# PEER layers: V sums in groups of four on 32-column tiles of TensorE, a ring of eight V buffers, two banks pairs for the token-major copy, and an earlier first dot

### What is the reference?

```python
def one_block(xb):                       # xb: 128 tokens x 1024
    q = (xb @ w_q).reshape(128, 8, 2, 128)
    s = jnp.einsum('thpd,phkd->thpk', q, keys)
    vals, idx = lax.top_k(s, 16)
    cand = (vals[:, :, 0, :, None] + vals[:, :, 1, None, :]).reshape(128, 8, 256)
    cidx = (idx[:, :, 0, :, None] * 128 + idx[:, :, 1, None, :]).reshape(128, 8, 256)
    top_s, pos = lax.top_k(cand, 16)
    e = jnp.take_along_axis(cidx, pos, axis=-1)
    g = jax.nn.softmax(top_s, axis=-1)
    ue, ve = jnp.take(u, e, axis=0), jnp.take(v, e, axis=0)
    act = jax.nn.gelu(jnp.einsum('thkd,td->thk', ue, xb))
    return jnp.einsum('thk,thkd->td', g * act, ve)
```

### Which lines change?

The gather of V for one slot index now brings, on each group of 32 partitions, rows of four choices of 32 tokens: expert numbers are moved between partitions by 16 small matmuls (`move_experts`), and so are the weights (`move_weights`). Four gathers make a group, and TensorE sums a group with eight matmuls of 128x32 weights, each quarter of the accumulator's partitions by its own. The weights are spread into 32-wide blocks by one VectorE operation a head (`spread_weights`), where ScalarE made sixteen 128x128 diagonals. `V_RING` goes from 4 to 8, with its signals in fours, and `LAG` from 20 to 24. `f_tok` has two homes in PSUM, taken in turn by tiles. The accumulator is copied out by ScalarE in the next tile's first head. At the start only head 0 is chosen ahead of the dots; the choices of heads 1 and 2 go two steps behind each dot of head 0. The second half of layer 1's norm moves from the start into heads 1 to 4. The loops over tiles are unrolled, and the constant tables are split, the ones of the odd layer being loaded there. The sums are the same apart from their order.

```diff
 SLOTS = PH * TOPK
+GROUPS = SLOTS // 4
 PIECE_J = 4
 PIECES = 2 * N_MOD * KT // PIECE_J
 MOD_RING = 2
-U_RING, V_RING = 8, 4
-LAG = 20
+U_RING, V_RING = 8, 8
+QUADS = 4
+QROWS = P // QUADS
+LAG = 24
 NEG = -3.0e38
...
             u_rows = psb("u_rows", [P, U_RING, D])
-            v_rows, _ = view(weights, peer_free, V_RING, D)
-            diag = psb("diag", [P, TOPK, P])
+            v_low, _ = view(weights, peer_free, 4, D)
+            v_high = psb("v_rows", [P, V_RING - 4, D])
+            v_rows = [v_low[:, r] for r in range(4)] + [v_high[:, r] for r in range(V_RING - 4)]
...
-            f_tok = ps[:, 0:2, :].rearrange("p a b -> p (a b)")
-            acc = ps[:, 2:4, :]
-            q_ps, s_ps = ps[:, 4, 0:2 * P], ps[:, 5, 0:2 * NK]
+            f_tok = [ps[:, 2 * b:2 * b + 2, :].rearrange("p a b -> p (a b)") for b in range(2)]
+            acc = ps[:, 4:6, :]
+            q_ps, s_ps = ps[:, 7, 0:2 * P], ps[:, 7, 2 * P:2 * P + 2 * NK]
+            moved_ps = ps[:, 6, 0:TOPK]
             dve_steps = psem("dve_steps")
-            norm = late and peer_norm(layer, late, 6)
-            next_norm = ahead and ahead(4)
+            norm = late and peer_norm(layer, late, 2)
+            next_norm = ahead and ahead(1)
...
                     def gather_v(t, s):
-                        pool.wait_ge(v_added, t * SLOTS + (s + 1 + SLOTS - V_RING))
+
+                        at = s % 4 * 4 + s % TOPK // 4
+                        if s % TOPK == 0:
+                            pool.wait_ge(experts_moved, t * PH + s // TOPK + 1)
+                            pool.sem_inc(turn, 1)
+                        pool.wait_ge(v_added, (t + 1) * GROUPS + (s - V_RING) // 4 + 1)
                         pool.sem_inc(turn, 1)
                         pool.indirect_dma_start(
-                            out=v_rows[:, s % V_RING, :], out_offset=None, in_=peer_v[layer],
+                            out=v_rows[s % V_RING], out_offset=None, in_=peer_v[layer],
                             in_offset=bass.IndirectOffsetOnAxis(
-                                ap=expert[:, s // TOPK, s % TOPK:s % TOPK + 1], axis=0)
+                                ap=expert_q[:, s // TOPK, at:at + 1], axis=0)
                         ).then_inc(v_landed[s % V_RING], 16)
 
...
-                        tile(t, True)
-                    tile(tiles - 1, False)
+                    for t in range(tiles):
+                        tile(t, t < tiles - 1)
...
+                    def keep_sum(t):
+
+                        act.wait_ge(v_added, (t + 2) * GROUPS)
+                        at = uT[:, :, tokens_of(t)]
+                        for half in range(2):
+                            last = act.activation(at[:, 4 * half:4 * half + 4, :],
+                                                  acc[:, half].rearrange("p (a b) -> p a b", a=4), ACT.Copy)
+                        last.then_inc(sum_taken, 1)
...
-                            for k in range(TOPK):
-                                s = j * TOPK + k
-                                if k == 0:
-                                    act.wait_ge(weight_ready, t * PH + (j + 1))
-                                if k == 3 and (j < 4 or more):
-                                    take_q(t * PH + (j + 4))
-                                if k == 0 and (j < 6 or more):
-                                    soften(t * PH + (j + 2), j % 2)
-                                if k == 6 and (j < 4 or more):
-                                    take_scores(t * PH + (j + 4), (j + 4) % PH)
-                                if next_norm and not more and (j, k) == (6, 0):
-
-                                    act.wait_ge(y_added, 2 * next_norm.tokens // P)
-                                    next_norm.act_squares(act)
-                                if next_norm and not more and (j, k) == (7, 8):
-                                    next_norm.act_root(act)
-                                act.wait_ge(v_added, t * SLOTS + (s + 1 + SLOTS - TOPK))
-                                act.activation(diag[:, k], ident, ACT.Copy,
-                                               scale=weight[:, j, k:k + 1]).then_inc(diag_ready, 1)
+                            if j < 6 or more:
+                                soften(t * PH + (j + 2), j % 2)
+                            if norm and t == 0 and j == 3:
+                                norm.act_root(act)
+                                norm.act_affine(act, [slice(0, norm.tokens)],
+                                                lambda d, _: gain[:, layer, 1, d, 1:2],
+                                                lambda d, _: modc[:, layer, 3, d, 1:2])
+                            if j == 0 and t > 0:
+                                keep_sum(t - 1)
+                            if j < 4 or more:
+                                take_q(t * PH + (j + 4))
+                                take_scores(t * PH + (j + 4), (j + 4) % PH)
+                            if norm and t == 0 and j == 1:
+                                norm.act_squares(act)
...
+                            chain(dve.scalar_tensor_tensor(out=expert_f[:, h % 2], in0=picked[:, 0],
+                                                           scalar=float(NK), in1=picked[:, 1], op0=ALU.mult,
+                                                           op1=ALU.add))
+                            dve.tensor_copy(expert[:, h], expert_f[:, h % 2]).then_inc(expert_ready, 1)
+
+                    def keep_experts(n, h):
+
+                        dve.wait_ge(experts_out, n + 1)
+                        dve.tensor_copy(expert_q[:, h], moved_ps).then_inc(experts_moved, 1)
+
+                    def spread_weights(t, j):
+
+                        dve.wait_ge(weights_out, t * PH + j + 1)
+                        if t * PH + j >= 2:
+                            dve.wait_ge(v_added, GROUPS + (t * PH + j - 1) * TOPK // 4)
+                        full = [P, TOPK, QROWS]
+                        dve.tensor_tensor(diag[:, j % 2], moved_ps.unsqueeze(2).to_broadcast(full),
+                                          col("eye").unsqueeze(1).to_broadcast(full),
+                                          ALU.mult).then_inc(diag_ready, 1)
...
+                                if k == 4 and t * PH + j > 0:
+                                    spread_weights(*divmod(t * PH + j - 1, PH))
+                                if k == 7 and t * PH + j > 0 and (j < 7 or more):
+                                    keep_experts(t * PH + j + 1, (j + 1) % PH)
+                                if t * PH + j == 0 and k in (1, 10):
+                                    keep_experts(k // 10, k // 10)
+                                if norm and t == 0 and (j, k) == (3, 8):
+                                    norm.dve_mean(dve)
+                                if norm and t == 0 and (j, k) == (4, 2):
+                                    norm.dve_scale(dve, norm_steps)
...
-                                if j < 6 or more:
+                                if t * PH + j == 0:
+                                    for i in (2 * k, 2 * k + 1):
+                                        choice(chain, i % TOPK, 1 + i // TOPK, 1 + i // TOPK)
+                                elif j < 6 or more:
                                     choice(chain, k, t * PH + (j + 2), (j + 2) % PH)
...
                     chain = Steps(dve, own)
-                    for n in range(2):
-                        for k in range(TOPK):
-                            choice(chain, k, n, n, behind=n > 0)
-                        if n == 0 and norm:
-                            norm.dve_mean(dve)
+                    for k in range(TOPK):
+                        choice(chain, k, 0, 0, behind=False)
                     norm_steps = Steps(dve, dve_steps)
-                    if norm:
-                        norm.dve_scale(dve, norm_steps)
-                    with dve.Fori(0, tiles - 1) as t:
+                    for t in range(tiles):
                         dve.sem_clear(own)
-                        tile(Steps(dve, own), t, True)
-                    dve.sem_clear(own)
-                    tile(Steps(dve, own), tiles - 1, False)
+                        tile(Steps(dve, own), t, t < tiles - 1)
+                    spread_weights(tiles - 1, PH - 1)
...
                     def tile(t, more):
                         for j in range(PH):
-                            for k in range(TOPK):
-                                if not more and k == 8 and j < 2 * tiles - 2:
+                            move_weights(t, j)
+                            if j < 6 or more:
+                                move_experts(t * PH + (j + 2), t * PH + j + 1)
+                            if next_norm and not more and j == 6:
+                                next_norm.pe_sums(pe, ones[:])
+                            for g in range(4):
+                                if not more and g == 2 and j < 2 * tiles - 2:
```

(140 more changed lines are left out.)

60 lines of the change are left out of this document (25 added, 35 removed).

### What did one profiled run look like?

The page is one execution under the profiler, slowest core; times in us unless marked ns, Lnnn a source line. Parts: engine busy times, 40 slices in busy tenths (PEclk is TensorE's granted clock), DMA queues, the critical chain, the costliest instruction groups (busy, mean ns, idle before and its releaser), DMA issues. The chain is left out here.

```text
span 2868.5 us, 26803 instructions
## 1 busy us (share of the span) xinstructions
PE 2306.9 (80%) x7296; PEld 1114.6 (39%) x7296; DVE 1650.0 (58%) x4025; ACT 565.5 (20%) x1497; POOL 1453.2 (51%) x1548
## 2 busy tenths in 40 slices
PE   7998848788788887887878887999865887888787
PEld 3445623333333333333333333555562333333333
DVE  3223486666666666666666652255658666666651
ACT  2561211111111111111111112134421111111112
POOL 0000066766666666667666773000016667667773
PEclk9998979999999999999999999999888999999998
DMA  8347399999999999999999997310049999999996
GB/s 361 147 179 304 120 340 382 395 379 382 359 379 392 389 375 364 381 397 383 376 397 383 400 396 274 143 59 1 27 187 354 376 388 391 384 392 377 401 408 213
DMA packets 231774, 913.22 MB, mean 318 GB/s; under 512 B 25537, under 2 KB 27713, under 8 KB 224833
## 3 DMA queue, kind: packets, MB, share of 16 engines
q0 software_dynamic: 221184, 805.40, 72.5%
q1 hardware_dynamic: 10432, 105.99, 9.2%
HBM read 910.25 MB, written 1.05 MB: 318 GB/s over the span
## 5 line engine op out<-in xcount | busy, mean ns | idle before, releaser
L1068 PE MATMUL banks<-weights,peer_diag 128*128 128x512 f32 x3072 | 1490.4, 617 | 464.1 <-DMA weights<-in_peer_v_dram,peer_expert 319.1
L962 DVE CUSTOM_DVE_ANT_0 peer_u_rows<-peer_u_rows,banks 128x1024 f32<-128x1024 f32 x768 | 937.4, 1221 | 644.2 <-DMA peer_u_rows<-in_peer_u_dram,peer_expert 590.3
L755 POOL DMA_INDIRECT peer_u_rows<-in_peer_u_dram,peer_expert x768 | 727.1, 947 | 814.6 <-issue 502.0
L1068 PEld LDWEIGHTS banks<-weights,peer_diag 128*128 128x128 f32 x3072 | 537.8, 191 | 1355.9 <-issue 892.8
L764 POOL DMA_INDIRECT weights<-in_peer_v_dram,peer_expert x768 | 721.3, 939 | 415.6 <-issue 191.9
L831 ACT ACTIVATE peer_diag<-cols,peer_weight 128x128 f32<-128x128 f32 x768 | 237.5, 388 | 11.6 <-PE banks L1068 11.0
L1022 PEld LDWEIGHTS banks<-peer_xs,weights 128*128 128x128 f32 x1536 | 182.9, 196 | 28.4 <-issue 19.1
L1022 PE MATMUL banks<-peer_xs,weights 128*128 128x128 f32 x1536 | 183.9, 279 | 9.0 <-ACT peer_xs L788 9.0
L793 ACT ACTIVATE peer_q<-banks 128x256 f32<-128x256 f32 x48 | 18.4, 384 | 680.3 <-PE banks L1022 680.3
L813 ACT ACTIVATE peer_gelu_t<-peer_gelu_t 128x16 f32<-128x16 f32 x48 | 10.4, 216 | 630.6 <-DVE peer_gelu_t L985 630.6
L601 PE MATMUL banks<-uT,weights 128*128 128x512 f32 x224 | 99.4, 602 | 4.7 <-ACT uT L156 4.7
(11 more groups left out here) (242 smaller groups left out, 1638.8 us busy)
## 6 DMA issues: line engine op xcount, KB each, us to landing
weights<-in_mod_w_dram SPq DMA_DIRECT2D x24, 2048.0 KB, 9.1
weights<-in_peer_q_dram SPq DMA_DIRECT2D x8, 2048.0 KB, 13.3
peer_u_rows<-in_peer_u_dram,peer_expert POOLq DMA_INDIRECT x768, 6.4
weights<-in_peer_v_dram,peer_expert POOLq DMA_INDIRECT x768, 6.4
weights<-in_od_dram SPq DMA_DIRECT2D x4, 2048.0 KB, 14.6
weights<-in_ev_in_dram SPq DMA_DIRECT2D x7, 1024.0 KB, 24.8
even_mixer<-in_ev_out_dram SPq DMA_DIRECT2D x1, 4096.0 KB, 14.0
weights<-in_od_out_dram SPq DMA_DIRECT2D x1, 4096.0 KB, 13.5
```

The source lines that it names most:

```text
L755: pool.indirect_dma_start(out=u_rows[:, s % U_RING, :], out_offset=None, in_=peer_u[layer], in_offset=bass.IndirectOffsetOnAxis(ap=expert[ ...
L962: dve.tensor_tensor_reduce(out=u_rows[:, r], in0=u_rows[:, r], in1=f_tok, scale=1.0, scalar=0.0, op0=ALU.mult, op1=ALU.add, accum_out=dot[ ...
L1068: last = pe.matmul(acc[:, half], diag[:, k], v_rows[:, r, half * 512:half * 512 + 512], start=(s == 0), stop=(s == SLOTS - 1))
```

### How fast was the old version?

| what | value |
|---|---|
| time, median of 3 runs (lowest, highest) | 2862.96 us (2861.06, 2864.89) |
| the profiled execution, its span | 2870.3 us, 2868.5 us |
| busy share PE, PEld, DVE, ACT, POOL | 80%, 39%, 58%, 20%, 51% |
| indirect gathers: queue, MB, share of 16 DMA engines | q0, 805.40 MB, 72.5% |
| V sums on TensorE (L1068) | 3072 records, 1490.4 us busy |
| dots on VectorE (L962) | 768, 937.4 us busy, mean 1221 ns |
| gathers issued by GpSimd (L755 U, L764 V) | 768 each, mean 947 and 939 ns |

### Faster or slower?

Change in run time: -4.1%.

| | before | after |
|---|---|---|
| time, median (lowest, highest) | 2863.93 us (2861.06, 2873.66) | 2747.52 us (2746.78, 2749.74) |
| ratio, 95% interval | | 0.9589 (0.9566 to 0.9613) |
| span of the profiled execution | 2868.5 us | 2748.0 us |
| mean granted clock of TensorE | 0.962 | 0.725 |

A forecast was written before the change was run, and what follows sets the result against it. The prediction took GpSimd's gather issue, 2.48 us a slot with the DMA engines full behind it, as the bound. Its terms summed as 2863 - 140 - 20 - 5 + 10 = 2708; it forecast 2705 us, range 2670 to 2780.

The forecast's parts named there:

- Faster sums are worth nothing by themselves: In the PEER parts, TensorE's saved time was claimed worth nothing beyond freeing GpSimd, as gathered bytes and issue count stay.
- The pace is the floor, 2.48 us a slot: In the PEER parts, GpSimd's gather issue was claimed to set the floor: 1.24 us a gather, 2.48 a slot.
- 140 us for the queries: In 40 heads with queries, GpSimd's wait for V buffers, about 3.5 us a head, was to go: some 140 us.
- 20 for the tile changes: At four tile changes, the wait for the single token-major copy was to go: a few us each, say 20 together.
- 10 us of small stalls from the weights' trip through TensorE: Weights going from VectorE through TensorE and back, with a slot or two to spare, were to add 10 us in all.
- the later norm's 5 us: In layer 1, making the norm later was to gain about 5 us.
- hardly moves: At the start, dots begin some 6 us earlier but carry two choices; first V gather, 383.03 before, was to hardly move.
- The rival, column tiles one after another: In TensorE's sums, groups take four times as long, buffers return late, dots are held back: near 2900 us; slower 0.04.

### Why was the prediction right in direction and range, and 42 us too low?

**The main cause.** The kernel is faster because GpSimd no longer has to wait for V buffers. Before, it issued a gather every 1.24 us except once a head: TensorE made the next query (3.73 us), its V sums stood still, the four V buffers were full, and GpSimd stood about 3 us. Eight V buffers cover that. With the ring raised from four to eight in the kernel before and the sums left as they were (full 128x128 diagonals, one copy home, V 20 slots behind U), the time fell from 2870 us in its own comparison to 2733.5 us, ratio 0.9524, where the whole change has 0.9589. The pauses on the V sums between the first V and the last U gather, 120 us before, were gone with four more buffers but for 33 us at tile changes.

**Faster sums are worth nothing by themselves: borne out, as far as the runs go.** The forecast said that TensorE's saved time has no value beyond freeing GpSimd. TensorE's V sums went from 1490 to 649 us and the time by 116 us; the kernel with eight buffers and the slow sums, TensorE 83% busy, is 14 us faster than the change. The change with V 20 instead of 24 slots behind U took 2722.7 us, so column tiles, second home and new start together are worth 11 us on top of the buffers. Column tiles with four buffers were not run.

**The pace is the floor, 2.48 us a slot: right.** In the change, the parts with U and V gathers in turn ran 29 and 14 us above that pace, against 123 and 48 us before. The gathers moved 409 and 415 GB/s in two stretches with queries. The Trainium skill (DMA: Bandwidth & Descriptors, "Where 436 GB/s comes from") puts the ceiling of the fabric's ports at 435 GB/s, and has the HBM side, about 358 a core, bind transfers from HBM. Stretches of 50 us reached 419 here before the change and 420 with V 20 slots behind: under the first figure and well above the second, and there the measurement decides.

**140 us for the queries and 20 for the tile changes: near in sum, the tile changes too small.** Before, GpSimd stood 171 us above its pace in the parts with both kinds of gathers; the two terms name 160 of them. The price of 3.5 us a head was a little high: the gap read was 3.40 us, of which 0.30 is the normal one, which gives 3.1 us, or 124 over the 40 heads. Eight buffers alone took off 130 of the 171. Of the 40 left, 33 stood at the four tile changes, in gaps of 7.2 to 10.4 us, where the forecast had 20 in all. The second home takes that away: with a single copy home the otherwise changed kernel took 2793.3 us, 46 us more, because VectorE stood 19 us at a tile change and GpSimd 12. That this is more than with eight buffers alone may come from V being 24 and not 20 slots behind U; it was not tried apart.

**10 us of small stalls from the weights' trip through TensorE: too small, and the largest miss.** By the forecast some 20 us would stay above the pace (171, less 160, and 10 of stalls), and 44 did; the steady parts gave 127 us where 150 were forecast. TensorE moves a head's weights only after the last V group of the head before. With V 24 slots behind U, VectorE stood for that 497 us in all, and behind it GpSimd now and then for a dot, 31 us of the 44. With V 20 slots behind and all else kept, VectorE's wait was 104 us and GpSimd's pauses for dots 7.5; pauses of 15.5 us on the V sums came in their place, and 33 us stayed above the pace.

**The start: the later norm's 5 us came, and "hardly moves" is the other step that failed.** The first V gather came 48.1 us after the first U gather instead of 33.6 in layer 0, and 47.8 instead of 38.0 in layer 1; set against the pace of the U gathers ahead of it, that loses 9.5 us in layer 0 and 4.8 in layer 1. The norm was moved out of layer 1's start alone, and the 4.7 us between the two are about the 5 us forecast for it. The forecast saw that the dots of head 0 carry two choices, but let the earlier first dot pay for it (it came 9 us earlier, 5 of them since the whole part began earlier) and did not price the four more U gathers that LAG, the distance of V behind U, puts ahead of the first V gather when it goes from 20 to 24. Those are paced by VectorE's dots of head 0 with two choice steps behind each, one dot every 2.1 to 2.9 us and one after 3.6, not by GpSimd's 1.24. With LAG put back to 20 alone the kernel took 2722.7 us, 25 less. Set against the pace, 11.5 us of that lay in the two starts, 10 in the parts between, and 4 in the two tails, where only V gathers are left. With both heads chosen first, as before the change, it took 2745.5 us: no gain from the reordered start shows, though the first V gather came 6 us earlier in each layer without it.

**The sum of the misses.** The steady parts fell 23 us short of the forecast, and the starts 19 (5 to be gained there, 14 lost); the tails gave 9 that no term named, and the rest of the span lost 1. That is 34 us. The other 8 lie in the numbers compared: the forecast of 2705 lay 3 us under its own sum of 2708, the profiled executions differ by 4 us more than the medians, and the kernel before took 1 us more than the 2863 it started from.

**The rival, column tiles one after another: fell.** It would have ended near 2900 us. A group of four slots took 3.64 us, 16 records of 128x512, at a granted clock of 0.50, that is 1.2 GHz; the weights of the next four column tiles were loaded every 0.85 us. Before, at 2.4 GHz, twelve records one after another took 5.42 us, one about every 0.43 us. At half the clock one record would take about 0.86 us, an estimate from that. So four column tiles ran in the time of one record. The Trainium skill (TensorE: Matmul & The Clock Gate, "Part 3: Packing small matmuls — row/col tiling") says that matmuls on different column groups run concurrently, with 2.38 times measured for three; the trace agrees with the overlap.

### What carries over to other kernels?

When one engine issues all transfers, look for its pauses and for what returns the buffers it waits for. A ring must cover the longest thing its consumer does in between (here a query of 3.7 us and one late diagonal), not its average load. Here four more buffers gave nearly all of it, with the consumer 83% busy. Price a longer lag between two streams at both ends, where only one stream runs, and for what it makes late in between: four slots more cost 25 us here, more than twice the 11 us that column tiles, second home and new start together add to the eight buffers (2733.5 to 2722.7 us at the shorter lag). Count a single shared copy at every tile change with the distance between its writer and its reader.

### What did the runs show of the hardware that was not expected?

With the column tiles TensorE's granted clock fell: 1.00 in the steady stretches of the two kernels with 128x128 diagonals, 0.71 and 0.63 in those of the change, and 0.72 to 0.74 as the mean of the change and its three variants, against 0.96. TensorE then idles 4.8 us before a group on average (916.6 us before 192 groups, 7.15 us before the one at 599.24 us), where it idled 0.60 us before a slot (464.1 us before 768). That the idling brings the clock down was not tried apart from the rest of the change. The groups run mostly at 1.2 GHz (granted 0.50 to 0.58 in five of them), the query between them at 0.95 granted, nearly all of it at 2.4 GHz. While U and V gathers alternate, no pause of GpSimd beyond its normal gap ends on the V sums in the change. What the lower clock costs elsewhere, in the weights' trip or in the tails, was not tried.

The same load at the same pace can hang in the queues for very different times: with eight V buffers alone the median gather landed 10.4 us after its issue, at 415 GB/s, against 6.4 us before, 6.3 us in the whole change and 7.4 us in the change with LAG 20, which have as many buffers. In that kernel it grows while GpSimd issues without a pause: 7.8 us for the gathers issued from 400 to 450 us, 9.4 from 500 to 550, 11.8 from 600 to 650. After the 9.30 us pause at the tile change it was 9.5 (700 to 800), and later 13.0 (900 to 1000). A gather brings 128 rows of 4,096 bytes and GpSimd issues one every 1.24 us, which is 422 GB/s, and 415 were moved, so the transfers fall behind by about 1.7 us in 100 (an estimate from these two rates; 4.0 us in 200 were measured). So with the pauses gone the DMA side is nearly as tight as the issue. Why the rate is 415 there and up to 420 with LAG 20 was not tried. While U and V gathers alternate, the longer flight cost GpSimd no pause outside the tile changes.
